# First weight matrix in four loads, identity transposes on PE, and other orders at the start, at the layers' border and inside each layer of a two-layer hybrid encoder

## The chip, the core and the metric

One core of one Trainium2 chip runs the whole program. The metric is the device time of one execution in microseconds. PE is the matrix engine (PEld its weight loads), DVE the vector engine, ACT the scalar engine, POOL the GpSimd engine, SP the engine that here only issues loads and stores.

## The reference

Two encoder layers over 256 tokens of width 1024, all in float32. Each layer is a mixing sublayer, a mixture of experts, and a per-layer embedding, each followed by a LayerNorm of `alpha*h + sublayer(h)`. Cut to what matters here:

```python
def mixing_sublayer(h, cos, sin, w_in, ...):
    u = h @ w_in                                    # (256, 1024) @ (1024, 8720)
    z, xbc, dt_raw, q, k, v, pu, gate_logits = _split(u, IN_SIZES)
    y_ssd = ssd_mixer(z, xbc, dt_raw, ...)          # convolution over xbc, chunked scan
    y_att = swa_sink_attention(q, k, v, sinks, cos, sin)   # rotary q and k, window 128
    y_pool = multiscale_pool(pu, pool_w, pool_scale)
    merged = sum(sigmoid(gate_i) * (y_i @ w_branch[i]))
    return merged @ w_out

h = x
for i in range(2):
    h = layer_norm(alpha * h + mixing_sublayer(h, ...), ln1_g[i], ln1_b[i])
    h = layer_norm(alpha * h + hierarchical_moe(h, ...), ln2_g[i], ln2_b[i])
    ple = (p[i] @ ple_w_proj[i]) * sigmoid(h @ ple_w_gate[i])
    h = layer_norm(alpha * h + ple, ln3_g[i], ln3_b[i])
```

## The kernel before

**Tiles.** The 256 tokens are two tiles of 128 (`t` is 0 or 1); the residual stream `h` stays in SBUF, tokens on partitions. A product needs `h` with features on partitions, so PE transposes it (`transposes`, L629 to L637, 8 transposes of 128x128 a tile, into two banks, "halves" `j`), ACT copies a half out as `hT` rounded to float32r (`evict_split`), and DVE writes what the rounding left off, `hT_lo` (`transposed_remainder`, L1757 to L1762).

**Weights.** All weight matrices go through a ring of three slots of 2 MB (`ring`; `UNITS` lists them in order, `q0, q1, kv, pu0, pu1, xbc0, ...`). SP issues the two 1 MB loads of a unit when `unit_free` says that the unit two before it has had its first product (L570). A unit is worked in four pieces of 128x1024: ACT rounds a piece into `weight_hi` (four buffers; `q0`, `out0` and `ple_gate0` have their own, `early_hi` and `late_hi`), DVE, or POOL for the few that `remainder_on_pool` names (L106), subtracts it from the weight in place (`weight_lo`), and PE then makes three products for each 128 rows, lo*hi, hi*hi and hi*lo (`product`, L639 to L647; `features`, L709 to L726, for the matrices whose output has features on partitions). One piece and one tile of tokens are six products of 128x512.

**Order.** There is no scheduler: each engine's order is the order in which its function is written, and engines meet through counting semaphores. `taken(name)` waits until a PSUM bank has been evicted, `split(unit, i)` until a piece's remainder is there, `free` until a bank can be written.

**The start (layer 0).** SP loads 80 KB of constants (the identity among them), `x`'s tile 0, and `q0`; ACT issues `x`'s tile 1. DVE computes the rotary angles, ACT their sines (L1247 to L1250), then the loads of the other constants are issued. POOL waits for its one remainder of `q0`, and then for `params_free`, which DVE counts up behind the sines, before it issues twelve small parameter loads (L1632 to L1660). PE transposes tile 0 and runs `q0` by `tokens_in_turn` (L675), tile 1's transposes behind piece 2.

**The layers' border.** The last gate of a layer, `pg0` and `pg1`, and `q0`, `q1` of the next run by `tokens_by_tile` (L694): tile 0 with both matrices, then tile 1. `second_tile` (L811) puts tile 1's transposes behind `q1`'s piece 1 of tile 0 and `q0`'s piece 0 of tile 1. DVE meanwhile forms the gated residual (`embedded`, L2238), normalises it (`normalised`, L2045), and makes remainders, in the order of L2247 to L2281. `rope` (L1725) rotates a tile of q and frees its bank; the four rotations and the remainders of `kv` and `pu0` stand in L1771 to L1780.

**Inside a layer.** `qk_transposes` (L728) transposes the rotated q and k, twelve a tile into banks 5 to 7, behind `pu1`; `scores(1)` (L738) stands ahead of the fourth convolution matrix, in banks 4 to 7, which `mixed` used before it.

## Time and profile before

| what | value |
|---|---|
| median of 3 runs | 1124.15 us (1123.93 to 1127.14) |
| the profiled execution's own time | 1121.37 us |
| its span, first to last instruction | 1119.6 us |
| busy: PE, DVE, ACT, POOL | 1071.0, 890.0, 659.6, 94.0 us |
| mean granted clock of PE | 0.987 |
| loaded from HBM | 227.43 MB, 204 GB/s over the span |

The profile is of one execution. In a timeline row the first number is the start, the second the time from the start of the group's first to the end of its last instruction, and in brackets stands how long the engine was idle before it and what ended that. Starts of products follow each other more closely than their durations say, since they are pipelined. A granted clock of 1.00 is 2.4 GHz and 0.50 is 1.2 GHz.

### The profile page before, as it was taken

The page shows a single profiled execution, that of the slowest core. Times are in us where ns is not written, and L with a number is a line of the kernel's source. Part 1 is how long each engine was busy: PE and PEld are TensorE (multiplying, and loading weights), DVE is VectorE, ACT ScalarE, POOL GpSimd, SP SyncE. Part 2 cuts the span into 40 slices and gives each one's busy share as a digit, 9 for nine tenths or more (in the row PEclk, how much of TensorE's full clock was granted, in tenths as well). Part 3 has the DMA queues.
Part 4 walks back from the last instruction along what each step waited for, and adds up shares of the span by engine and source line. Part 5 has one row for each costly group of instructions (what it writes and reads, how often), then busy time and mean ns, then how long its engine had stood idle before and what let it go on. Part 6 is the DMA issues. An engine that isn't in the chain of part 4 may idle for free.

```text
span 1119.6 us, 14278 instructions
## 1 busy us (share of the span) xinstructions
PE 1071.0 (96%) x5466; PEld 849.2 (76%) x5466; DVE 890.0 (79%) x1249; ACT 659.6 (59%) x885; POOL 94.0 (8%) x81
## 2 busy tenths in 40 slices
PE   4999999999999999999998999999999999999996
PEld 3889987788877666766776898778888777776765
DVE  4757898967976889988886388988778867999987
ACT  4354376665653777877433445766655547777853
POOL 3000000342000000001120000004410000000010
PEclk9999999999999999999899999999999999999998
DMA  8652464444443689996465433634445445999942
GB/s 301 200 175 89 142 226 150 151 151 141 173 150 116 237 328 368 365 363 253 155 181 194 151 114 112 247 116 133 148 163 186 152 188 188 361 368 366 371 153 75
DMA packets 79273, 229.49 MB, mean 205 GB/s; under 512 B 6304, under 2 KB 8736, under 8 KB 66912
## 3 DMA queue, kind: packets, MB, share of 16 engines
q1 hardware_dynamic: 76224, 219.90, 53.9%
q0 software_dynamic: 2688, 7.17, 2.2%
q10 hardware_dynamic: 288, 1.43, 0.3%
q8 instruction: 48, 0.79, 0.3%
q14 instruction: 25, 0.20, 0.1%
HBM read 227.43 MB, written 1.05 MB: 204 GB/s over the span
## 4 chain that ended last, share of the span: by engine, by line
PE 85%; DVE 6%; DMA 5%; ACT 2%; issue 1%; SPq 0%; DVEq 0%
PE bank L643 22%; PE bank L644 21%; PE bank L647 21%; DMA ring<-in_exp_w_up 3%; PE bank L718 3%; PE bank L724 3%; PE bank L721 3%; DVE weight_lo L1750 1%; DMA ring<-in_ple_w_gate 1%; PE bank L636 1%; ACT weight_hi L1269 1%; PE bank L854 1%; PE bank L933 1%; PE bank L1054 1%; DMA ring<-in_w_in 1%
## 5 line engine op out<-in xcount | busy, mean ns | idle before, releaser
L1269 ACT ACTIVATE weight_hi<-ring 128x1024 fp32r<-128x1024 f32 x384 | 394.9, 1056 | 297.5 <-PE bank L644 180.3
L1750 DVE TENSOR_TENSOR weight_lo<-ring,weight_hi 128x1024 fp32r<-128x1024 f32 x374 | 451.3, 1245 | 131.9 <-ACT weight_hi L1269 126.5
L647 PE MATMUL bank<-weight_lo,hT 128*128 128x512 f32 x544 | 216.1, 397 | 0.0
L643 PE MATMUL bank<-weight_hi,hT_lo 128*128 128x512 f32 x448 | 182.0, 406 | 7.0 <-issue 4.2
L644 PE MATMUL bank<-weight_hi,hT 128*128 128x512 f32 x448 | 178.6, 399 | 0.0
L647 PEld LDWEIGHTS bank<-weight_lo,hT 128*128 128x128 f32 x544 | 103.9, 191 | 25.3
L643 PE MATMUL bank<-weight_hi,hS_lo 128*96 128x512 f32 x256 | 103.3, 404 | 3.4 <-DVE weight_lo L1750 2.0
L643 PEld LDWEIGHTS bank<-weight_hi,hT_lo 128*128 128x128 f32 x448 | 84.8, 189 | 28.3 <-issue 8.5
L644 PE MATMUL bank<-weight_hi,hS 128*96 128x512 f32 x256 | 101.0, 395 | 0.0
L644 PEld LDWEIGHTS bank<-weight_hi,hT 128*128 128x128 f32 x448 | 84.9, 190 | 18.5
L647 PE MATMUL bank<-weight_lo,hS 128*96 128x512 f32 x240 | 94.3, 393 | 0.0
L718 PE MATMUL bank<-hT_lo,weight_hi 128*128 128x256 f32 x256 | 73.6, 287 | 0.0
L724 PE MATMUL bank<-hT,weight_lo 128*128 128x256 f32 x256 | 72.3, 282 | 0.0
L721 PE MATMUL bank<-hT,weight_hi 128*128 128x256 f32 x256 | 72.2, 282 | 0.0
L1665 POOL TENSOR_TENSOR uT_split<-cst,rt 128x512 fp32r<-128x512 f32 x16 | 26.3, 1644 | 413.9 <-PE bank L779 358.1
L643 PEld LDWEIGHTS bank<-weight_hi,hS_lo 128*96 128x96 f32 x256 | 42.2, 165 | 24.2 <-issue 6.3
L644 PEld LDWEIGHTS bank<-weight_hi,hS 128*96 128x96 f32 x256 | 41.4, 162 | 14.2
L647 PEld LDWEIGHTS bank<-weight_lo,hS 128*96 128x96 f32 x240 | 38.8, 162 | 16.2
L644 PE MATMUL bank<-weight_hi,poolT 128*128 128x512 f32 x128 | 50.6, 395 | 0.0
L643 PE MATMUL bank<-weight_hi,uT_split 128*96 128x512 f32 x128 | 50.5, 394 | 0.0
L647 PE MATMUL bank<-weight_lo,poolT 128*128 128x512 f32 x128 | 50.5, 394 | 0.0
L644 PE MATMUL bank<-weight_hi,uT_split 128*96 128x512 f32 x128 | 50.4, 394 | 0.0
(305 smaller groups left out, 1854.0 us busy)
## 6 DMA issues: line engine op xcount, KB each, us to landing
ring<-in_w_in SPq DMA_DIRECT2D x68, 1024.0 KB, 7.5
ring<-in_exp_w_gate SPq DMA_DIRECT2D x32, 1024.0 KB, 4.8
ring<-in_exp_w_up SPq DMA_DIRECT2D x32, 1024.0 KB, 7.1
...
```

Of the source, the lines that this page charges most:

```text
L636: last = tr(ps((name, t, j))[:, i * P:(i + 1) * P], src[:, t, f:f + P], ident)
L643: start = mm(out_, reduced(al), reduced(bh), start=first, stop=False)
L644: middle = mm(out_, reduced(ah), reduced(bh), start=False, stop=False)
L647: return start, mm(out_, reduced(ah), reduced(bl), start=False, stop=last)
L718: start = mm(o, reduced(hi[:, k, :]), reduced(hT_lo[:, k, :]), start=k == 0, stop=False)
L721: middle = mm(o, reduced(hi[:, k, :]), reduced(hT[:, k, :]), start=False, stop=False)
L724: last = mm(o, reduced(lo[:, k, :]), reduced(hT[:, k, :]), start=False, stop=k == KT - 1)
L854: last = mm(ps(("mixed", j))[:, i * SEQ:(i + 1) * SEQ], w[:, j, k, i * P:(i + 1) * P], pooled[:, 2 * j + k, :], start=k == 0, stop=k == 1)
L933: last = mm(ps(("y", n))[:, r * SSD_P:(r + 1) * SSD_P], E[:, n % 2, r, :], xdt[:, c, hd * SSD_P:(hd + 1) * SSD_P], start=True, stop=True)
L1269: nc.scalar.activation(reduced(hi), whole, ACT.Copy).then_inc(piece_rounded, 1)
L1665: last = nc.gpsimd.tensor_tensor(reduced(dst[:, n % 2, :]).rearrange("p (r l) -> p r l", r=SSD_R), upto.unsqueeze(1).broadcast_to([P, SSD_ ...
L1750: V.tensor_tensor(reduced(lo), whole, hi, ALU.subtract).then_inc(remainder_ready["dve"], 1)
```

## The change

1. **The first matrix in four loads.** `q0` is loaded in four pieces of 512 KB, each with its own semaphore, and ACT rounds a piece when it has landed. `x`'s tile 1 goes on SP's queue between pieces 1 and 2, no longer on ACT's.
2. **Identity transposes.** PE starts with eight transposes of the identity as soon as the identity is there, and makes sixteen more behind tile 0's transposes. Their results are not used.
3. **Start orders.** Tile 0's halves are evicted around piece 0's rounding; tile 1's transposes come behind piece 1; the angles move on DVE from the front to behind tile 1's operands, the sines on ACT behind `q1`, the other constants' load behind `kv`. `params_free` is counted up at the start, and POOL's remainder of `q0` (both layers) goes to DVE, so POOL's parameter loads are issued first thing, and in layer 1 right behind the last LayerNorm's parameters.
4. **The border.** DVE's order between `normalised(2, 0)` and the second tile's operands is another one, and `kv`'s remainders stand behind the third rotation and not the second in layer 1.
5. **Inside a layer.** `qk_transposes` go behind pieces 1 and 3 of `pu1`, `scores(1)` between the two halves of `xbc3`; ACT's evictions follow.
6. **The end.** The output is stored in four parts of 256 KB, not two of 512 KB.

```diff
@@ -105,7 +105,7 @@
-    return {("q", 0): (3,), ("ple_gate", 0): (3,), ("ple_gate", 1): (0,)}.get(unit, ())
+    return {("ple_gate", 0): (3,), ("ple_gate", 1): (0,)}.get(unit, ())
...
@@ -559,8 +561,16 @@
         def _(sp):
-            sp.dma_start(cst[:, 0:NFIRST], consts[:, 0:NFIRST]).then_inc(start_loads[0], 16)
+            sp.dma_start(cst[:, 0:NFIRST], consts[:, 0:NFIRST]).then_inc(ident_loaded, 16)
             sp.dma_start(h[:, 0, :], x[0, 0:P, :]).then_inc(start_loads[0], 16)
+            first = w_in[0].rearrange("(k p) n -> p k n", p=P)[:, :, COL_Q:COL_Q + HALF]
+            for i in range(PIECES):
+                ks = slice(2 * i, 2 * i + 2)
+                sp.dma_start(ring[:, 0, :].rearrange("p (k n) -> p k n", k=KT)[:, ks, :],
+                             first[:, ks, :]).then_inc(first_pieces[i], 16)
+                if i == 1:
+                    sp.dma_start(h[:, 1, :], x[0, P:2 * P, :]).then_inc(start_loads[1], 16)
+            sp.sem_inc(unit_full[0], 16 * UNIT_DMAS)
             for L in range(DEPTH):
...
@@ -598,13 +608,15 @@
                             pairs.append((dst[:, i * D:(i + 1) * D], ple_proj[L, i * P:(i + 1) * P, :]))
-                    for d, s in pairs:
+                    for d, s in pairs if L + u else ():
                         sp.dma_start(d, s).then_inc(unit_full[u % RING], 16)
...
             for t in range(TT):
-                sp.wait_ge(h_ready, 12 * DEPTH + 2 * t + 2)
-                sp.dma_start(out[0, t * P:(t + 1) * P, :], h[:, t, :]).then_inc(stored, 16)
-            sp.wait_ge(stored, 32)
+                for j in range(2):
+                    cols = slice(j * HALF, (j + 1) * HALF)
+                    sp.wait_ge(h_ready, 12 * DEPTH + 2 * t + j + 1)
+                    sp.dma_start(out[0, t * P:(t + 1) * P, cols], h[:, t, cols]).then_inc(stored, 16)
+            sp.wait_ge(stored, 64)
...
@@ -618,8 +630,15 @@
                 pe.sem_inc(bank_free[b], 1)
-            pe.wait_ge(start_loads[0], 32)
-            pe.wait_ge(start_loads[1], 16)
+            pe.wait_ge(ident_loaded, 16)
+            def warm(count):
+                for _ in range(count):
+                    tr(ps(("q0", 0))[:, 0:P], ident, ident)
+            warm(8)
+            pe.wait_ge(start_loads[0], 16)
             for L in range(DEPTH):
...
@@ -679,14 +698,14 @@
                     for t in range(TT):
-                        if operand is not None:
-                            pe.wait_ge(*taken((operand[0], t, 1), L))
                         pe.wait_ge(*free((name, t), L))
                         for i in range(PIECES):
+                            if operand is not None and i % 2 == 0:
+                                pe.wait_ge(*taken((operand[0], t, i // 2), L))
                             if t == 0:
...
                             token_piece(name, unit, t, i, lhs)
-                            if operand is not None and t == 0 and i == 2:
+                            if operand is not None and t == 0 and i == 1:
                                 operand[1](1)
...
@@ -706,7 +725,7 @@
-                def features(name, unit):
+                def features(name, unit, then=None):
...
@@ -724,6 +743,8 @@
                         done(last, (name, b))
+                        if b == 0 and then is not None:
+                            then()
...
@@ -804,8 +825,15 @@
                 h2 = (hT, hT_lo)
+                def first_transposes(t):
+                    if t == 1:
+                        pe.wait_ge(start_loads[1], 16)
+                    h_transposed("hT1", t, 0)
+                    if t == 0:
+                        warm(16)
                 if L == 0:
-                    tokens_in_turn("q0", ("q", 0), h2, ("hT1", lambda t: h_transposed("hT1", t, 0)))
+                    tokens_in_turn("q0", ("q", 0), h2, ("hT1", first_transposes))
                     tokens("q1", ("q", 1), h2)
...
@@ -817,14 +845,12 @@
                 tokens("pu0", ("pu", 0), h2)
-                tokens("pu1", ("pu", 1), h2)
+                tokens("pu1", ("pu", 1), h2, lambda i: qk_transposes(i // 2) if i % 2 else None)
...
                 done(tr(ps("vec")[:, 0:VEC_ROWS], vecrows[0:VEC_ROWS, :], ident[0:VEC_ROWS, 0:VEC_ROWS]), "vec")
-                for t in range(TT):
-                    qk_transposes(t)
                 features("xbc0", ("xbc", 0))
...
@@ -856,8 +882,7 @@
                     done(last, ("mixed", j))
-                scores(1)
-                features("xbc3", ("xbc", 3))
+                features("xbc3", ("xbc", 3), lambda: scores(1))
...
@@ -1242,12 +1267,6 @@
-            act.dma_start(h[:, 1, :], x[0, P:2 * P, :]).then_inc(start_loads[1], 16)
-            act.wait_ge(angles_ready, 1)
-            nc.scalar.activation(sinT[:], ang[:, 2], ACT.Sin)
-            nc.scalar.activation(cosT[:], ang[:, 3], ACT.Sin).then_inc(sines_done, 1)
-            act.dma_start(cst[:, NFIRST:NCONST], consts[:, NFIRST:NCONST]).then_inc(const_loaded, 16)
             for L in range(DEPTH):
...
@@ -1320,18 +1339,28 @@
                 if L == 0:
-                    rounding(("q", 0), (0,))
-                    evict_split("hT1", hT, 0)
-                    rounding(("q", 0), (1, 2, 3))
+                    evict_split("hT1", hT, 0, (0,))
+                    for i in range(PIECES):
+                        act.wait_ge(first_pieces[i], 16)
+                        rounding(("q", 0), (i,))
+                        if i == 0:
+                            evict_split("hT1", hT, 0, (1,))
                     evict_split("hT1", hT, 1)
                     rounding(("q", 1))
+                    act.wait_ge(angles_ready, 1)
+                    nc.scalar.activation(sinT[:], ang[:, 2], ACT.Sin)
+                    nc.scalar.activation(cosT[:], ang[:, 3], ACT.Sin).then_inc(sines_done, 1)
                 rounding(("kv", 0))
+                if L == 0:
+                    act.dma_start(cst[:, NFIRST:NCONST], consts[:, NFIRST:NCONST]).then_inc(const_loaded, 16)
                 rounding(("pu", 0))
...
                 evict_pair("pu0", 0, xtok, ACT.Copy)
-                rounding(("xbc", 0))
-                evict_pair("pu1", 1, xtok, ACT.Copy)
+                rounding(("xbc", 0), (0, 1))
                 for t in range(TT):
+                    if t == 1:
+                        rounding(("xbc", 0), (2, 3))
+                        evict_pair("pu1", 1, xtok, ACT.Copy)
                     for j in range(2):
...
@@ -1625,10 +1654,6 @@
-                if L:
-                    pool.wait_ge(h_ready, L * 12 + 2)
-                    pool.sem_inc(passed_wait, 1)
-                remainders(("q", 0))
                 pool.wait_ge(params_free, L + 1)
...
@@ -1697,28 +1722,6 @@
             dve.sem_inc(h_ready, 4)
-            for t in range(TT):
-                dve.wait_ge(start_loads[t], 32 - 16 * t)
-            dve.wait_ge(pos_loaded, 16)
...
-            for t in range(TT):
...
-            dve.wait_ge(sines_done, 1)
-            lk(V.tensor_scalar(nsinT[:], sinT[:], -1.0, None, ALU.mult))
             dve.sem_inc(params_free, 1)
...
@@ -1761,12 +1764,39 @@
+                def angles():
+                    for t in range(TT):
+                        dve.wait_ge(start_loads[t], 16)
+                    dve.wait_ge(ident_loaded, 16)
+                    dve.wait_ge(pos_loaded, 16)
...
+                    for t in range(TT):
...
                 if L == 0:
+                    transposed_remainder("hT1", hT, hT_lo, 0, (0,))
                     remainders(("q", 0), (0,))
-                    transposed_remainder("hT1", hT, hT_lo, 0)
-                    remainders(("q", 0), (1, 2))
+                    transposed_remainder("hT1", hT, hT_lo, 0, (1,))
+                    remainders(("q", 0), (1, 2, 3))
                     transposed_remainder("hT1", hT, hT_lo, 1)
+                    angles()
                     remainders(("q", 1))
+                    dve.wait_ge(sines_done, 1)
+                    lk(V.tensor_scalar(nsinT[:], sinT[:], -1.0, None, ALU.mult))
...
@@ -1776,8 +1806,9 @@
                     dve.wait_ge(*taken(name, L))
-                    if step % 2 == 1:
-                        remainders(("kv", 0) if step == 1 else ("pu", 0))
+                    if step == L + 1:
+                        remainders(("kv", 0))
+                remainders(("pu", 0))
                 V.memset(xin[:, :, :, 0:3], 0.0)
...
@@ -2235,13 +2266,15 @@
                     remainders(("ple_gate", 0), (0, 1, 2))
-                def embedded(t, j):
+                def embedded(t, j, then=None):
...
                     lk(V.scalar_tensor_tensor(out=d, in0=d, scalar=ALPHA, in1=g, op0=ALU.mult, op1=ALU.add))
+                    if then is not None:
+                        then()
                     return half_moments(t, j)
...
@@ -2263,22 +2296,25 @@
                 normalised(2, 0)
-                if more:
-                    transposed_remainder("hT1", hT, hT_lo, 0, (0,))
-                    remainders(("q", 0), (1,), L + 1)
-                    transposed_remainder("hT1", hT, hT_lo, 0, (1,))
-                    remainders(("q", 0), (2,), L + 1)
+                if not more:
+                    embedded(1, 0)
+                    moments(1, embedded(1, 1))
+                    normalised(2, 1)
+                    continue
                 embedded(1, 0)
-                moments(1, embedded(1, 1))
-                if more:
-                    remainders(("q", 1), (0, 1), L + 1)
+                remainders(("q", 0), (1,), L + 1)
+                transposed_remainder("hT1", hT, hT_lo, 0, (0,))
+                remainders(("q", 0), (2,), L + 1)
+                transposed_remainder("hT1", hT, hT_lo, 0, (1,))
+                remainders(("q", 0), (3,), L + 1)
+                remainders(("q", 1), (0,), L + 1)
+                moments(1, embedded(1, 1, lambda: remainders(("q", 1), (1,), L + 1)))
+                remainders(("q", 1), (2,), L + 1)
                 normalised(2, 1, (0,))
-                if more:
-                    remainders(("q", 1), (2, 3), L + 1)
-                    transposed_remainder("hT1", hT, hT_lo, 1, (0,))
+                remainders(("q", 1), (3,), L + 1)
+                transposed_remainder("hT1", hT, hT_lo, 1, (0,))
                 normalised(2, 1, (1,))
-                if more:
-                    transposed_remainder("hT1", hT, hT_lo, 1, (1,))
+                transposed_remainder("hT1", hT, hT_lo, 1, (1,))
...
```

What the orders become, as rows in program order of one engine (line, operation, out<-in, shape, xcount of equal neighbours). **PE at the start**, before and then with the change; L636 is L655 with the change, and the first products of `q0` are L643, L644, L647, which become L662, L663, L666:

```order
L636 MATMUL bank<-cst,h 128x128 x8
L643 MATMUL bank<-early_hi,hT_lo 128x512
L644 MATMUL bank<-early_hi,hT 128x512
L647 MATMUL bank<-weight_lo,hT 128x512
```

```order
L638 MATMUL bank<-cst 128x128 x8
L655 MATMUL bank<-cst,h 128x128 x8
L638 MATMUL bank<-cst 128x128 x16
L662 MATMUL bank<-early_hi,hT_lo 128x512
L663 MATMUL bank<-early_hi,hT 128x512
L666 MATMUL bank<-weight_lo,hT 128x512
```

Twenty-four transposes of the identity stand before and behind tile 0's eight.

**DVE at the border**, from the end of tile 0's normalisation to tile 1's first operand half. Before (L2055 ends tile 0's normalisation; L1761 is an operand half, L1750 a remainder, L2242, L2244 and L2036 one half of the gated residual, L2053 with L2055 one normalised half):

```order
L2055 SCALAR_TENSOR_TENSOR h<-h,rstd,lnp 128x512
L1761 TENSOR_TENSOR hT_lo<-bank,hT 128x4x128
L1750 TENSOR_TENSOR weight_lo<-ring,early_hi 128x1024
L1761 TENSOR_TENSOR hT_lo<-bank,hT 128x4x128
L1750 TENSOR_TENSOR weight_lo<-ring,early_hi 128x1024
L2242 TENSOR_TENSOR G<-G,xtok 128x512
L2244 SCALAR_TENSOR_TENSOR h<-h,G 128x512
L2036 BN_STATS stats<-h 128x6
L2242 TENSOR_TENSOR G<-G,xtok 128x512
L2244 SCALAR_TENSOR_TENSOR h<-h,G 128x512
L2036 BN_STATS stats<-h 128x6
L2042 BN_AGGR mv<-stats 128x2
```

With the change (L2273, L2275, L2067 are the residual half, L1753 a remainder, L1764 an operand half):

```order
L2086 SCALAR_TENSOR_TENSOR h<-h,rstd,lnp 128x512
L2273 TENSOR_TENSOR G<-G,xtok 128x512
L2275 SCALAR_TENSOR_TENSOR h<-h,G 128x512
L2067 BN_STATS stats<-h 128x6
L1753 TENSOR_TENSOR weight_lo<-ring,early_hi 128x1024
L1764 TENSOR_TENSOR hT_lo<-bank,hT 128x4x128
L1753 TENSOR_TENSOR weight_lo<-ring,early_hi 128x1024
L1764 TENSOR_TENSOR hT_lo<-bank,hT 128x4x128
L1753 TENSOR_TENSOR weight_lo<-ring,early_hi 128x1024
L1753 TENSOR_TENSOR weight_lo<-ring,weight_hi 128x1024
L2273 TENSOR_TENSOR G<-G,xtok 128x512
L2275 SCALAR_TENSOR_TENSOR h<-h,G 128x512
```

One residual half moved to the front of the operand halves, and remainders of `q0` (piece 3) and `q1` (piece 0) stand ahead of the other.

## Rows read from the trace of the kernel before

**Rows 1.** The page, busy time, share of the span and instructions of each engine:

```profile
PE 1071.0 (96%) x5466; PEld 849.2 (76%) x5466; DVE 890.0 (79%) x1249; ACT 659.6 (59%) x885; POOL 94.0 (8%) x81
```

**Rows 2.** Timeline of PE at the start: start, length, then as above:

```profile
6.20 1.97 PE L636 MATMUL bank<-cst,h 128*128 128x128 f32 x8 [6.20 <-DMA h<-in_x]
16.43 0.80 PE L643 MATMUL bank<-early_hi,hT_lo 128*128 128x512 f32 x1 [8.27 <-DVE hT_lo L1761]
...
19.54 0.40 PE L644 MATMUL bank<-early_hi,hT 128*128 128x512 f32 x1
...
21.85 0.40 PE L647 MATMUL bank<-weight_lo,hT 128*128 128x512 f32 x1
...
30.36 0.40 PE L643 MATMUL bank<-weight_hi,hT_lo 128*128 128x512 f32 x1
```

**Rows 3.** Timeline of PE around three restarts, two at the layers' border:

```profile
532.89 1.11 PE L636 MATMUL bank<-cst,h 128*128 128x128 f32 x4 [2.98 <-DVE h L2055]
...
535.47 0.77 PE L643 MATMUL bank<-late_hi,hT_lo 128*128 128x512 f32 x1
...
538.47 0.40 PE L644 MATMUL bank<-late_hi,hT 128*128 128x512 f32 x1
...
569.54 0.76 PE L643 MATMUL bank<-weight_hi,hT_lo 128*128 128x512 f32 x1 [2.75 <-DVE weight_lo L1750]
...
573.74 0.60 PE L636 MATMUL bank<-cst,h 128*128 128x128 f32 x4
...
593.21 0.77 PE L643 MATMUL bank<-weight_hi,hT_lo 128*128 128x512 f32 x1 [4.21 <-issue]
```

**Rows 4.** Waits of PE: who for whom, us in total, times, longest:

```profile
PE bank L756 <- DVE poolT_lo L1864: 2.3, 2, 1.1
PE bank L734 <- ACT qkT L1241: 2.1, 2, 1.1
```

**Rows 5.** DMA: POOL's queue in 0 to 30; stretches with clock, DMA share, GB/s last:

```profile
q0 software_dynamic: 539, 0.80, 13.6%
...
10.00:12.00 2.00, 0.00 (x0) 0.00 (x0) 0.81 (x4) 0.40 (x2) 0.00 (x0) 1.00 1.05 401
...
568.00:570.00 2.00, 0.46 (x1) 0.49 (x2) 1.97 (x4) 0.77 (x2) 0.00 (x0) 0.76 0.87 126
```

**Rows 6.** Timelines of ACT and of DVE at the start:

```profile
12.86 1.06 ACT L1269 ACTIVATE early_hi<-ring 128x1024 fp32r<-128x1024 f32 x1 [1.73 <-DMA ring<-in_w_in]
13.82 1.07 ACT L1257 ACTIVATE hT<-bank 128x512 fp32r<-128x512 f32 x2
...
7.47 0.17 DVE L1703 CAST posf<-posi 128x2 f32<-128x2 int32 x1 [7.47 <-DMA posi<-in_positions]
...
10.50 0.20 DVE L1719 TENSOR_SCALAR rt<-rt 128x64 f32<-128x64 f32 x1
...
15.09 1.28 DVE L1761 TENSOR_TENSOR hT_lo<-bank,hT 128x512 fp32r<-128x512 f32 x2
16.29 2.35 DVE L1750 TENSOR_TENSOR weight_lo<-ring,early_hi 128x1024 fp32r<-128x1024 f32 x2
```

**Rows 7.** Timeline of DVE at the layers' border:

```profile
559.97 0.69 DVE L1761 TENSOR_TENSOR hT_lo<-bank,hT 128x512 fp32r<-128x512 f32 x1 [2.86 <-ACT hT L1257]
...
571.29 0.75 DVE L2055 SCALAR_TENSOR_TENSOR h<-h,rstd,lnp 128x512 f32<-128x512 f32 x1
...
591.04 0.68 DVE L1735 TENSOR_TENSOR P<-bank,cosT 128x512 f32<-128x512 f32 x1
```

**Rows 8.** Timelines of PE and DVE around the second scores of layer 0:

```profile
127.32 0.92 PE L756 MATMUL bank<-qkT 64*128 64x192 f32 x8
...
136.08 1.94 DVE L1828 SCALAR_TENSOR_TENSOR p_segs<-bank,cst 128x384 f32<-128x384 f32 x4
...
141.79 4.62 DVE L1750 TENSOR_TENSOR weight_lo<-ring,weight_hi 128x1024 fp32r<-128x1024 f32 x4
```

**Rows 9.** Busy time of PE, PEld, DVE, ACT, POOL in a stretch; clock, DMA share, GB/s:

```profile
120.00:160.00 40.00, 38.85 (x239) 33.53 (x238) 36.90 (x76) 22.23 (x35) 0.00 (x0) 1.00 0.52 174
```

36 lines of the change are left out of this document (19 added, 17 removed).

## The prediction

> **What bounds the kernel now.** I read the page first. PE is busy for 96% of the span [rows 1], and the chain of waits runs through it for most of its length, so the time is PE's work plus its gaps, and a change that leaves the work alone can only win gaps. The waits of PE, then the timelines of each engine around the long ones, say where the gaps are. The first is at the start: eight transposes at 6.20, then nothing until the first product at 16.43, and the second weight matrix begins at 30.36 [rows 2]. Two are at the border of the layers, 2.75 us before 569.54 and 4.21 us before 593.21 [rows 3]; 2.98 us before 532.89 is left as it is. Two kinds occur once in each layer, before the second half of the q, k transposes (2.1 us in both layers together) and before the second scores (2.3 us in both) [rows 4]. The reader is also to see the price behind a gap: products start 0.44 us apart from 16.43 to 19.54 (seven steps) and 0.23 us apart from there to 21.85 (ten steps) [rows 2]; these are the 1.2 and 2.4 GHz levels. The windows view gives a granted clock of 1.00 before the first product [rows 5], so at the very start I go by the spacing and not by that column.
>
> Terms: a piece of a weight is a rounding on ACT of 1.06 us and a remainder on DVE of 1.15 to 1.23 us [rows 6]; one piece times one tile of tokens is six products, 1.4 us at full clock and 2.6 us at half [rows 2].
>
> **The start.** Before, the first product waits for the whole matrix: ACT starts rounding at 12.86, released by the load [rows 6]. By then the loads ahead are 80 KB, both halves of x and 2 MB. In the new order the same bytes stand ahead of piece 3, since x's second half goes in between pieces 1 and 2. So piece 3 lands no earlier than 12.8, unless something else moved, and something did: POOL's twelve parameter loads, which waited behind a remainder and the sines, are now issued from 2 us on. What they moved inside the first 30 us took 13.6% of 16 engines, 4.1 us of all of them [rows 5]. Piece 3 therefore lands between 12.8 (they find room of their own) and 16.9 (all of them ahead). I take 14.3, nearer the lower end, because the two large ones are the last of the twelve and meet only pieces 2 and 3; piece 2 is 512 KB or 1.3 us earlier at the 401 GB/s of the row [rows 5], 13.0. The 882 KB of constants leave this stretch altogether, which pays most of it back before the second matrix: 14.3 plus 2 MB at that rate is 19.5, and I allow one more.
>
> PE: eight identity transposes once the 80 KB are in (about 4.5, an estimate: x, issued behind them, had landed by 6.20), x's first half at 6.2, then sixteen identity transposes. Eight took 1.97 us at half clock, a step of 0.21 [rows 2], so PE is free for products at 11.3; piece 0 is ready by 10.9 (x's two evictions on ACT and remainders on DVE, 0.53 and 0.64 us each [rows 6], lie between). Six products at half clock end at 13.9, piece 1 at 15.4, eight transposes at 15.9, piece 2 (ready at 15.2) at 17.3, piece 3 (ready at 16.6) at 18.7; then 24 products of the second tile, whose operands DVE finishes at 17.9: 24.3. The angles, 3.2 us from 7.47 to 10.50 [rows 6], now stand on DVE between that and the second matrix's remainders: 21.2. Matrix 2 is rounded by 21.6 and its first remainder done at 22.8, so 24.3 stands: **6.1 us gained**. The sixteen transposes cost at most the 0.4 us by which they outlast piece 0. The sine table's load (new on ACT), the sines and the negation come behind the second matrix and in front of a rotation whose bank is needed 8 us later; nothing. The remainder that POOL did is one more on DVE, counted in the above.
>
> Does the filling hold the clock up? At 532.89 transposes ran for 2.6 us directly ahead of the products of 535.47, yet the spacing became short only at 538.47, 3.0 us after the first product; at the start it was 3.1 us after 16.43, with nothing ahead for 8 us [rows 2, 3]. So here transposes did not raise it, and I count the first products at half clock. The Trainium skill, TensorE: Matmul & The Clock Gate, Part 4 (PE-mode transpose), speaks against this part of the change too: transposes do not count as a busy engine. This trace agrees, as far as two restarts can show. By a clock already up, piece 0 would end at 11.9 instead, but pieces 2 and 3 hold PE to 18.0 and the second matrix starts at 23.6: 0.7 us more.
>
> **The border.** DVE idled 2.86 us until 559.97 [rows 7]. The new order puts the first residual half of tile 1 (three instructions of about 0.7 us, like the 0.69 of the row) into that hole, and adds two remainders (the one from POOL and one of the second matrix, 2.3 us) ahead of the normalised half that ended at 572.0 [rows 7]; with half a microsecond for ACT's rounding that half again ends at 572.0. PE gets the second matrix's first piece at 566.8 without the 2.75 us gap, waits 0.2 for its second, ends it at 569.6 and then waits 2.4 us for 572.0 to transpose. So the gap moves rather than goes; PE stood at this place at 573.74 [rows 3], a gain of 1.7, and the clock, which was low after all three gaps of 2.75, 2.98 and 4.21 us [rows 3], takes 1.1 to 1.3 back. I take 0.6, with 2.0 as the other end (clock kept). Then the 4.21 us: the third matrix waited for the bank that the rotation at 591.04 frees [rows 7], and that rotation stood behind four remainders which waited for ACT. It now stands ahead of them: DVE gets to it at about 584, and the third matrix's first remainder is done by 587.2, before PE's 588.2. The gap's 4.2 us go, and with them the slow steps behind it, seven of 0.44 instead of 0.23 as at the start [rows 2], 1.5 us. With the 0.6: **6.3 us**, ends 4.7 and 7.7. POOL's small loads of layer 1 go out before the second matrix's load instead of during it; that can only help there.
>
> **Inside each layer.** The twelve transposes of tile 0 go between two pieces of product, so their banks are evicted while PE multiplies: 1.07 us each layer, **2.1 us** [rows 4]. ACT now rounds two pieces after these evictions; the pieces are needed 8 us later. The second scores go between the halves of the last convolution matrix, 5.8 us later, when poolT_lo is long written: 1.15 each, **2.3 us** [rows 4]. Who waits: DVE's masking of these scores began at 136.08 [rows 8] and they now end at about 135.1, by 48 products of 0.12 us and the scores' 1.9 from 127.32 on. **The end:** the last store is 256 KB instead of 512 KB; of its transfer 0.65 us at 401 GB/s goes: 0.6, ends 0.2 and 0.9.
>
> **Sum:** 6.1 + 6.3 + 2.1 + 2.3 + 0.6 = 17.4 us. The profiled execution took 1121.37 us (span 1119.6) and would take 1104.0. The median of the runs, 1124.15, is 2.8 higher, and I forecast against that: 1106.8. What this kernel's measurement can tell from nothing is about 0.3%, 3.4 us.
>
> **Rivals.**
> - The filling does raise the clock. Against it is the restart at 532.89; for it, that other restarts had fewer transposes ahead. Then 0.7 more: 1106.1, and 1104.8 if the loads are light as well. Chance 0.15.
> - POOL's loads all come ahead of pieces 2 and 3. For it: at 568 to 570 the queues were 0.87 busy and moved 126 GB/s, where 401 was usual [rows 5], with small parameter loads in flight. Piece 3 at 16.9 is ready at 19.2, the second matrix starts at 26.2, a gain of 4.2: 1108.7. The Trainium skill, DMA: Bandwidth & Descriptors (Queues, rings and completion order), says that an engine takes turns between queues packet by packet, which would make it so. No row here shows the turns. Chance 0.15.
> - DVE becomes the bound from 120 to 170, where it is 92% busy [rows 9]. Its chain is untouched by the scores' move while PE arrives 1.15 us earlier; the next matrix's four remainders run from 141.79 [rows 8], the first to 142.9, and PE, which began on it at about 144.7, would now want it at 143.5. If the margin is gone, the 2.3 us (and 2.1 with it) come back as waits of products for weight_lo: 1109.1 to 1111.2. Chance 0.13.
> - The edits do not reach the border's waits (the rotation is late for another reason, or the first gap comes back whole): gain under 11 us, down to nothing measurable: 1113 to 1124. Chance 0.05.
> - Slower: POOL's small packets drag the first loads down. Up to the second matrix 5.3 MB are wanted, and 1.2 MB of POOL's with them; at 126 GB/s that is 51 us, the second matrix starts at 53 instead of 30.4, and less the 11.3 us of the other terms the kernel takes about 1135. It turns slower once the second matrix starts after 41.7, a mean rate below 165 GB/s. Against it: 401 GB/s at 10 to 12 [rows 5] with three queues active. Chance 0.02.
>
> **Numbers.** The forecast keeps 0.50; its own range is 1104 to 1109. From 1102.5 (start 8.1, border 7.7, end 0.9) to 1112 (start 4.2, border 4.7, half of the layers' 4.4) the first four cases are in but for their edges. Faster by over 0.3%: 0.95; within: 0.03; slower: 0.02.
>
> **What would show it.** First product near 11.3 with steps of 0.43 us; second matrix near 24; piece 3's rounding starting near 14.3; no gap before the third matrix of layer 1, and one of 2 to 3 us before its transposes near the border; no gap at the second q, k transposes or the second scores, and DVE's masking not waiting for PE. The forecast is wrong if weight_lo becomes a long wait of the products near 130 us after each layer's start, or if ACT waits for the second matrix beyond 22.

## The result, and the profile after

| | before | after |
|---|---|---|
| times of the runs, median (lowest to highest) | 1126.12 us (1122.93 to 1139.99), 19 runs | 1113.89 us (1107.63 to 1130.89), 19 runs |
| ratio to before | | 0.9895, 95% interval 0.9869 to 0.9921 |
| profiled execution, its span | 1121.37, 1119.6 us | 1121.67, 1119.9 us |

The change gains 11.8 us (8.9 to 14.8) where 17.4 were forecast. The ratios leave disturbed runs out, the medians hold all. The time lies outside the range on record. The profiled execution shows no gain at all, so two questions are open: what the start lost, and what took back the rest in this execution.

The page of the changed kernel, first the busy time by engine [rows 1], then the shares of the chain of waits by engine:

```profile
PE 1078.6 (96%) x5490; PEld 850.9 (76%) x5490; DVE 890.7 (80%) x1251; ACT 660.6 (59%) x886; POOL 88.6 (8%) x79
...
PE 79%; DMA 11%; DVE 6%; ACT 2%; issue 1%; SPq 1%; DVEq 0%
```

PE's waits in the changed kernel (us in total, times, longest):

```profile
PE bank L662 <- DVE weight_lo L1753: 13.8, 13, 3.6
PE bank L655 <- DVE h L2086: 8.1, 5, 3.0
PE bank L662 <- issue: 3.2, 5, 1.6
```

The waits for `qkT` and `poolT_lo` [rows 4] are gone. A new one is first: products wait 13.8 us, in thirteen places, for remainders; 5.2 us of it are two waits at the start (1.59 and 3.57 below), 7.5 us are eight waits from 380 to 530 us, in layer 0's experts. DMA is on the chain with 11%, where it had 5% before.

PE's timeline at the start and at the restarts (start, duration, ..., in brackets the idle time before and its end), against [rows 2, 3]:

```profile
2.74 1.97 PE L638 MATMUL bank<-cst 128*128 128x128 f32 x8 [2.74 <-DMA cst<-in_consts]
4.78 1.97 PE L655 MATMUL bank<-cst,h 128*128 128x128 f32 x8
6.54 2.09 PE L638 MATMUL bank<-cst 128*128 128x128 f32 x16
10.22 0.47 PE L662 MATMUL bank<-early_hi,hT_lo 128*128 128x512 f32 x1 [1.59 <-DVE weight_lo L1753]
...
13.36 1.03 PE L655 MATMUL bank<-cst,h 128*128 128x128 f32 x8
17.96 0.77 PE L662 MATMUL bank<-early_hi,hT_lo 128*128 128x512 f32 x1 [3.57 <-DVE weight_lo L1753]
18.53 0.63 PE L663 MATMUL bank<-early_hi,hT 128*128 128x512 f32 x1
...
23.22 0.63 PE L662 MATMUL bank<-early_hi,hT_lo 128*128 128x512 f32 x1
23.65 0.54 PE L663 MATMUL bank<-early_hi,hT 128*128 128x512 f32 x1
24.03 0.39 PE L666 MATMUL bank<-weight_lo,hT 128*128 128x512 f32 x1
...
29.13 0.40 PE L662 MATMUL bank<-weight_hi,hT_lo 128*128 128x512 f32 x1
...
576.66 0.92 PE L655 MATMUL bank<-cst,h 128*128 128x128 f32 x4 [1.88 <-DVE h L2086]
...
593.38 0.40 PE L662 MATMUL bank<-weight_hi,hT_lo 128*128 128x512 f32 x1
```

The first products come at 10.22, at full clock. Then PE stands 3.57 us before 17.96 and starts again at half clock, until 23.65. The second matrix begins at 29.13, where it began at 30.36 before. At the border the gap of 1.88 us stands before the transposes, and the third matrix has none. ACT's timeline names what PE waited for at 17.96: its products came behind piece 2 of the first matrix (15.50), and piece 3 (18.11) was later still; behind it the windows view of 10 to 12 us, whose last two columns are DMA share and GB/s:

```profile
15.50 1.06 ACT L1288 ACTIVATE early_hi<-ring 128x1024 fp32r<-128x1024 f32 x1 [5.13 <-DMA ring<-in_w_in]
18.11 1.06 ACT L1288 ACTIVATE early_hi<-ring 128x1024 fp32r<-128x1024 f32 x1 [1.55 <-DMA ring<-in_w_in]
...
23.53 3.91 ACT L1288 ACTIVATE weight_hi<-ring 128x1024 fp32r<-128x1024 f32 x4 [3.39 <-DMA ring<-in_w_in]
...
10.00:12.00 2.00, 1.78 (x7) 1.19 (x8) 1.81 (x3) 0.37 (x1) 0.00 (x0) 1.00 0.65 98
```

Piece 3 lands at 18.1 (ACT's rounding starts there, released by the load), and in the stretch where the kernel before moved 401 GB/s [rows 5] this one moves 98.

Where the profiled execution stood against that of before, by the first instruction of each step on PE:

| step | before | after | difference |
|---|---|---|---|
| second matrix, layer 0 | 30.36 | 29.13 | -1.23 |
| output product, layer 0 | 334.72 | 330.33 | -4.39 |
| first expert product, layer 0 | 379.91 | 375.54 | -4.37 |
| transposes behind the experts, layer 0 | 532.89 | 538.54 | +5.65 |
| output product, layer 1 | 886.87 | 884.53 | -2.34 |
| transposes behind the experts, layer 1 | 1082.89 | 1083.35 | +0.46 |

So layer 0's experts take 163.00 us where they took 152.98, and layer 1's 152.92 where they took 150.15. No edit of the change touches them. The other stretches gain what the ends hide: 1.2 us up to the second matrix, 3.2 from there to layer 0's output product, and 8.0 from the transposes behind layer 0's experts to layer 1's output product.

### The profile page after: what moved, and what is told of

It reads as the page before. It is cut to its first block, busy times and chain, and to the rows that moved or that the text cites. A ratio compares the mean times of both kernels' runs of the same rounds, so it can differ in the third digit from the quotient of the medians.

```text
span 1119.9 us, 14340 instructions
## 1 busy us (share of the span) xinstructions
PE 1078.6 (96%) x5490; PEld 850.9 (76%) x5490; DVE 890.7 (80%) x1251; ACT 660.6 (59%) x886; POOL 88.6 (8%) x79
## 4 chain that ended last, share of the span: by engine, by line
PE 79%; DMA 11%; DVE 6%; ACT 2%; issue 1%; SPq 1%; DVEq 0%
PE bank L662 20%; PE bank L663 19%; PE bank L666 19%; DMA ring<-in_exp_w_up 6%; PE bank L737 3%; PE bank L743 3%; PE bank L740 3%; DVE weight_lo L1753 2%; DMA ring<-in_w_in 2%; ACT weight_hi L1288 2%; DMA ring<-in_exp_w_down 2%; DMA ring<-in_ple_w_gate 2%; PE bank L655 1%; PE bank L880 1%; PE bank L958 1%; PE bank L1079 1%
## 5 line engine op out<-in xcount | busy, mean ns | idle before, releaser
L1753 DVE TENSOR_TENSOR weight_lo<-ring,weight_hi 128x1024 fp32r<-128x1024 f32 x374 | 450.1, 1241 | 133.5 <-ACT weight_hi L1288 127.6
L666 PE MATMUL bank<-weight_lo,hT 128*128 128x512 f32 x544 | 215.6, 396 | 0.0
L662 PE MATMUL bank<-weight_hi,hT_lo 128*128 128x512 f32 x448 | 181.3, 405 | 0.6 <-issue 0.6
L663 PE MATMUL bank<-weight_hi,hT 128*128 128x512 f32 x448 | 177.9, 397 | 0.0
L666 PEld LDWEIGHTS bank<-weight_lo,hT 128*128 128x128 f32 x544 | 103.7, 191 | 25.4
L662 PE MATMUL bank<-weight_hi,hS_lo 128*96 128x512 f32 x256 | 103.8, 405 | 7.8 <-DVE weight_lo L1753 6.3
L662 PEld LDWEIGHTS bank<-weight_hi,hT_lo 128*128 128x128 f32 x448 | 84.4, 188 | 22.0 <-issue 2.2
L663 PE MATMUL bank<-weight_hi,hS 128*96 128x512 f32 x256 | 100.8, 394 | 0.0
L663 PEld LDWEIGHTS bank<-weight_hi,hT 128*128 128x128 f32 x448 | 84.4, 188 | 18.5
L666 PE MATMUL bank<-weight_lo,hS 128*96 128x512 f32 x240 | 94.3, 393 | 0.0
L662 PEld LDWEIGHTS bank<-weight_hi,hS_lo 128*96 128x96 f32 x256 | 42.0, 164 | 31.9 <-issue 11.7
L662 PE MATMUL bank<-weight_hi,uT_split 128*96 128x512 f32 x128 | 50.9, 398 | 2.9 <-DVE weight_lo L1753 2.3
L663 PEld LDWEIGHTS bank<-weight_hi,hS 128*96 128x96 f32 x256 | 41.3, 161 | 13.7
L666 PEld LDWEIGHTS bank<-weight_lo,hS 128*96 128x96 f32 x240 | 38.7, 161 | 16.4
L663 PE MATMUL bank<-weight_hi,poolT 128*128 128x512 f32 x128 | 50.6, 396 | 0.0
L666 PE MATMUL bank<-weight_lo,poolT 128*128 128x512 f32 x128 | 50.4, 394 | 0.0
L663 PE MATMUL bank<-weight_hi,uT_split 128*96 128x512 f32 x128 | 50.3, 393 | 0.0
```

What stands on the lines that cost most here:

```text
L662: start = mm(out_, reduced(al), reduced(bh), start=first, stop=False)
L663: middle = mm(out_, reduced(ah), reduced(bh), start=False, stop=False)
L666: return start, mm(out_, reduced(ah), reduced(bl), start=False, stop=last)
L1753: V.tensor_tensor(reduced(lo), whole, hi, ALU.subtract).then_inc(remainder_ready["dve"], 1)
```

## The experiments

Each ratio is to the kernel before on the same chip. "Experts" is the time from layer 0's first expert product to the transposes behind the last, in the profiled execution.

### The loads at the start

Theory 1 was that POOL's parameter loads did it; the rival, that the four pieces do it by themselves.

**loads_late**
```diff
-            dve.sem_inc(params_free, 1)
-            dve.sem_inc(lnp_free, 1)
             for L in range(DEPTH):
...
                     lk(V.tensor_scalar(nsinT[:], sinT[:], -1.0, None, ALU.mult))
+                    dve.sem_inc(params_free, 1)
+                    dve.sem_inc(lnp_free, 1)
```


> The changed kernel, but the twelve parameter loads of POOL's queue wait until the sines are made, as they did before the change. Theory 1: these loads took the first matrix's place, so that piece 2 landed near 15.5 and piece 3 at 18.1 us and TensorE stood still for 3.57 us at half clock behind it. Then here piece 3 lands near 14.3, TensorE has no wait over 1 us between its first product and q1, q1 starts near 23.5 to 24.5 instead of 29.13, and the time is 4.5 to 6 us below the changed kernel's. Rival 2: four pieces and x1 on one queue land late by themselves. Then piece 3 lands at 17 or later, q1 starts after 28, and the time is within 1.5 us of the changed kernel's. In both, the part from q1 on is as in the changed kernel.

Ratio 0.9816 (0.9785 to 0.9847), median 1106.87 us of 6. ACT's timeline of it, then PE's second matrix:

```profile
11.49 1.06 ACT L1288 ACTIVATE early_hi<-ring 128x1024 fp32r<-128x1024 f32 x1 [1.44 <-DMA ring<-in_w_in]
12.86 1.07 ACT L1288 ACTIVATE early_hi<-ring 128x1024 fp32r<-128x1024 f32 x1 [0.30 <-DMA ring<-in_w_in]
...
22.41 0.40 PE L662 MATMUL bank<-weight_hi,hT_lo 128*128 128x512 f32 x1
```

Piece 3 lands 5.2 us sooner and the second matrix starts 6.7 us sooner, earlier than expected (12.86 for 14.3, 22.41 for 23.5 to 24.5). Theory 1 stands, the rival falls. The median is 7.0 us below the changed kernel's, where 4.5 to 6 were expected.

**lnp_late** holds back only the two loads of 512 KB, **small_late** only the ten small ones:
```diff
             dve.sem_inc(params_free, 1)
-            dve.sem_inc(lnp_free, 1)
...
+                    dve.sem_inc(lnp_free, 1)
```
```diff
-            dve.sem_inc(params_free, 1)
             dve.sem_inc(lnp_free, 1)
...
+                if L == 0:
+                    norm_rows()
                 pool.wait_ge(params_free, L + 1)
...
+                    dve.sem_inc(params_free, 1)
```
(`norm_rows` issues the two large loads.)

> The changed kernel, with only the two loads of the first norm's rows (512 KB each) held back; the ten small ones stay at the start. Of theory 1, form a (bytes: 1 MB at some 400 GB/s is 2.6 us of all engines, the small ones 0.2 us): piece 3 lands near 15.3, q1 starts near 25, and nearly all of loads_late's gain is here. Form b (the small packets clog the engines, as in the stretch 10 to 12 with a DMA share of 0.65 at 98 GB/s): piece 3 lands after 17 and q1 starts after 27.5. Rival 2: no difference from the changed kernel.

> The changed kernel, with the ten small parameter loads (rows of 64 bytes and the like) held back until the sines are made, and only the first norm's two broadcasts of 512 KB at the start: the mirror image of lnp_late. If the small packets clog the engines: the stretch 10 to 12 moves over 300 GB/s, piece 3 lands near 15 (12.9 of loads_late and up to 2.6 for the 1 MB of the two), q1 starts at 22.5 to 25 and the time is that of loads_late to 2 us. If any load of POOL's queue does it, whatever its size: piece 3 lands after 17 and q1 starts after 27.5, as in lnp_late (29.29).

| | loads at the start | piece 3 rounded from | second matrix | ratio (interval) |
|---|---|---|---|---|
| changed kernel | all twelve | 18.11 | 29.13 | 0.9895 (0.9869 to 0.9921) |
| lnp_late | ten small | 17.07 | 29.29 | 0.9893 (0.9839 to 0.9947) |
| small_late | two large | 15.53 | 25.04 | 0.985 (0.9797 to 0.9904) |
| loads_late | none | 12.86 | 22.41 | 0.9816 (0.9785 to 0.9847) |

Form b holds: at the second matrix the small ones do it. The two large ones cost 2.6 us, what 1 MB takes at 401 GB/s; the ten small ones, under 0.1 MB, cost 6.9 at the second matrix by themselves, and with them the large ones add nothing there. Piece 3 alone is 4.2 us later for the small ones (17.07), 2.7 for the large ones (15.53) and 5.2 for all; the rest up to the second matrix comes with half clock, at which thirteen products run behind PE's wait in the changed kernel (0.43 apart and not 0.23, 2.6 us). The DMA queues of 8 to 12 us (packets, MB, share of 16 engines), in the changed kernel and then in loads_late:

```profile
q0 software_dynamic: 175, 0.05, 55.1%
q1 hardware_dynamic: 263, 0.72, 47.2%
```

```profile
q1 hardware_dynamic: 737, 1.61, 103.7%
```

In 4 us of 16 engines (64 us) the 175 software packets took 35.3 us, 0.20 us each; the packets of loads_late's stretch, 2.2 KB in the mean, took 0.090. The mean hides two kinds: of the 175 packets in the trace, 76 of 512 bytes took 0.45 us each, 33.9 us in all, and 93 of 4 bytes took 0.009. Size alone does not explain the 0.45, as other packets of 512 bytes on this queue, at 7.1 to 7.8 us, took 0.027. Of the ten loads, four have rows of 512 bytes, five spread a row of 64 bytes over all 128 partitions and one a row of 16 bytes; which of them cost the time was not tried. The Trainium skill, DMA: Bandwidth & Descriptors (Rules for kernel authors), says that transfers under 64 KB are mostly overhead and should be made one. These rows agree, and here a neighbour paid: ten loads of 2 to 32 KB kept engines from a load of megabytes.

### The identity transposes

**no_warm** takes them out of the changed kernel, **ll_no_warm** out of loads_late:
```diff
-            warm(8)
...
-                    if t == 0:
-                        warm(16)
```


> The changed kernel without the 24 transposes of the identity. Theory 1 with the clock: the transposes raised the clock (the 16 ran at one in 0.13 us, the products of pieces 0 and 1 at 0.23 us a step), but the products then waited for piece 2 and the clock fell again, so that 13 products ran at 0.43 us. Without them the first twelve products run at 0.43, end near 17.5 just as piece 2 is there, and the clock is up by then: q1 starts at 26.5 to 29.1, so no loss, perhaps 2 us gained. Rival 3: the transposes are worth their place even so: q1 starts after 29.5 and the time is over 0.5 us above the changed kernel's. My recorded forecast (the transposes do nothing to the clock): the same start to 0.3 us.

> Both edits: parameter loads late and no transposes of the identity. If the pieces arrive in time (theory 1), the first products run at half clock from 10.2 to 15.5 and q1 starts near 24.3, as the forecast had it for the start, 0 to 1.5 us behind loads_late. Rival 2: q1 starts at 27 or later.

PE's first product in no_warm:

```profile
10.51 0.77 PE L661 MATMUL bank<-early_hi,hT_lo 128*128 128x512 f32 x1 [3.73 <-DVE weight_lo L1750]
```

It runs at half clock, where the changed kernel's (0.47) does not: the transposes raised the clock. The second matrix starts at 28.79 in no_warm (29.13 with them), although its piece 3 was rounded only from 18.97: the wait for piece 2 took what they gained, and a little more. Ratio 0.9878 (0.9844 to 0.9912), no different from the changed kernel's. With the loads out of the way they are worth 2.4 us at the second matrix (22.41 against 24.79), yet ll_no_warm's ratio is 0.9808 (0.9779 to 0.9838), median 1105.27, no worse than loads_late's. Both once more:

> loads_late once more, for its scatter and a second trace. Its first twelve products ran 2.38 us sooner than ll_no_warm's (q1 at 22.41 against 24.79), yet the medians were 1106.87 and 1105.27. Theory 5: the identity transposes' 2.4 us are real and lie under chance later (the experts' course, the router's jitter of 1 to 3 us): then over all runs of both calls the lowest and the median are 1 to 3 us below ll_no_warm's. Rival: what the start gains here is given back at a fixed place later in this kernel (the stretch from layer 1's output products to its experts, 47.50 against 44.86): then both times stay equal and the second trace shows 47.5 there again. Experts of layer 0: 153 to 156 us, or the slow course of 163 to 165.

> ll_no_warm once more beside loads_late_b: median 1104 to 1107, q1 at 24.8, experts of layer 0 at 153 to 156 us unless the slow course is chance for this kernel too (then 163 to 165 in this or other executions, and runs above 1113).

loads_late_b: 0.9789 (0.9745 to 0.9833), 1105.68 us, second matrix at 22.36, experts 167.20 us; its times fall apart into four of 1102.08 to 1105.68 and three of 1118.16 to 1123.82. ll_no_warm_b: 0.9814 (0.9776 to 0.9851), 1105.81 us (1103.82 to 1111.94), second matrix at 23.95, experts 153.22. Theory 5 is borne out by half. It asked for the lowest time and the median of both runs together to be 1 to 3 us below ll_no_warm's: the lowest is (1102.08 against 1103.82), the median is not (1106.76 against 1105.77). The rival's 47.50 us did not come again (45.92). What holds loads_late's median up is its upper group, whose profiled member is slow in the experts.

### The border and the inner parts, undone one at a time

All three start from ll_no_warm. **kv_back** and **inner_back**:
```diff
-                    if step == L + 1:
-                        remainders(("kv", 0))
-                remainders(("pu", 0))
+                    if step % 2 == 1:
+                        remainders(("kv", 0) if step == 1 else ("pu", 0))
...
-                tokens("pu1", ("pu", 1), h2, lambda i: qk_transposes(i // 2) if i % 2 else None)
+                tokens("pu1", ("pu", 1), h2)
...
-                features("xbc3", ("xbc", 3), lambda: scores(1))
+                scores(1)
+                features("xbc3", ("xbc", 3))
```
(the first piece is kv_back's, the rest inner_back's, which also has `qk_transposes` behind the vector transpose and ACT's old order); **dve_order_back** has DVE's order at the end of layer 0 as before:
```diff
-                embedded(1, 0)
-                remainders(("q", 0), (1,), L + 1)
                 transposed_remainder("hT1", hT, hT_lo, 0, (0,))
-                remainders(("q", 0), (2,), L + 1)
+                remainders(("q", 0), (1,), L + 1)
                 transposed_remainder("hT1", hT, hT_lo, 0, (1,))
-                remainders(("q", 0), (3,), L + 1)
-                remainders(("q", 1), (0,), L + 1)
-                moments(1, embedded(1, 1, lambda: remainders(("q", 1), (1,), L + 1)))
-                remainders(("q", 1), (2,), L + 1)
+                remainders(("q", 0), (2, 3), L + 1)
+                embedded(1, 0)
+                moments(1, embedded(1, 1))
+                remainders(("q", 1), (0, 1), L + 1)
```

> ll_no_warm with one part of the border undone: VectorE makes the kv remainders after the second, not the third step of layer 1, and pu's after the fourth, as before the change. By the forecast the wait of 4.21 us ahead of kv and some 1.5 us of slow steps behind it come back: border stretch (last transposes of layer 0 to the vector transpose of layer 1) 97 to 98 us instead of 91.98, time 5 to 6 us above ll_no_warm's. Rival: the gain at the border came from the order of q0 and q1 at the layer's end, and the kv step is worth under 2 us.

> ll_no_warm with the q, k transposes and the second scores back at their old places, ScalarE's order too. By the forecast 1.07 and 1.15 us come back in each layer, 4.4 us in all: time 4 to 5 us above ll_no_warm's, waits for qkT and poolT_lo in the list again with 2.1 and 2.3 us. Rival: between products they only displaced other work, and the time is within 1 us.

> ll_no_warm with VectorE's order at the end of layer 0 as before the change (all of q0's remainders ahead of tile 1's embedding, q1's pieces in pairs), its fourth q0 remainder still on VectorE. By the forecast this order was worth 0.6 us (0 to 2.0), and with the fourth piece ahead of the embedding at most 1.3 us more: border stretch 92.5 to 94 us instead of 91.98, time 0.5 to 2 us above. Rival: the order is what carries the border; the stretch is 96 us or more.

kv_back: 0.9852 (0.9805 to 0.9899), 1111.72 us, 6.4 above ll_no_warm's median and by the ratios 5.0 above; border stretch 97.15 us, 5.2 above. Its PE timeline has the old gap to the hundredth:

```profile
586.07 0.77 PE L661 MATMUL bank<-weight_hi,hT_lo 128*128 128x512 f32 x1 [4.21 <-issue]
```

inner_back: 0.987 (0.9822 to 0.9917), 1113.86 us, 8.6 above (7.0 by the ratios), more than the 4 to 5 expected though the intervals leave room; its timeline has the two old waits again, and from the second matrix to layer 0's output product it takes 2.2 us more (304.49 against 302.32):

```profile
72.15 1.54 PE L754 MATMUL bank<-cst,G 128*128 128x128 f32 x12 [1.07 <-ACT qkT L1266]
...
123.75 0.92 PE L776 MATMUL bank<-qkT 64*128 64x192 f32 x8 [1.15 <-DVE poolT_lo L1893]
```

dve_order_back: 0.9872 (0.9821 to 0.9923), 1111.62 us of four runs (1107.32 to 1116.28), border stretch 93.90 us: 1.9 more, in the expected band. The stretch scatters by itself: 90.9 to 92.5 us in the fourteen traces with all of the changes to the border and inside the layers, 95.4 to 97.6 in the three of the kernel before (before_pad with them). The time is 6 above, where 0.5 to 2 were expected, with a wide interval.

### The experts' slow course

**after_again** and **before_again** are the two kernels, unchanged.

> The changed kernel once more, unchanged, for one look. Layer 0's expert products took 163.00 us in its profiled execution, 152.98 before the change, and 153.4 to 155.5 in three of the four experiments so far. Theory 4: the expert stretch has a fast and a slow course from execution to execution, and the changed kernel's scatter (1107.6 to 1130.9) is this: then this look gives either about 153 to 156 us and a time near 1109 to 1112, or again 163 and near 1121; the rest of the trace stands to 1 us. Rival: the slow course belongs to this kernel's order, and comes with every execution.

> The kernel before once more, unchanged, for one look: if the slow course of the experts is a matter of the chip and not of the change, it can be seen here too (layer 0's experts 152.98 us in the first trace; six of its nineteen times lay above 1131, eight above the rest). One look either shows it (some 163, a time near 1132) or leaves it open; all other stretches within 1 us of the first trace.

after_again: experts 164.45 us, 1122.07 us. before_again: 153.40, 1124.68. What the slow course is shows in the median time from issue to landing of the loads in 380 to 530 us (the last column), of the changed kernel and then of before, and in windows of the changed kernel:

```profile
ring<-in_exp_w_up SPq DMA_DIRECT2D x13, 1024.0 KB, 9.2
```

```profile
ring<-in_exp_w_up SPq DMA_DIRECT2D x14, 1024.0 KB, 7.1
```

```profile
409.00:409.25 0.25, 0.25 (x2) 0.16 (x1) 0.25 (x1) 0.25 (x2) 0.00 (x0) 1.00 0.02 0
409.25:409.50 0.25, 0.25 (x2) 0.16 (x1) 0.25 (x1) 0.25 (x3) 0.00 (x0) 1.00 0.11 33
...
409.75:410.00 0.25, 0.25 (x3) 0.18 (x2) 0.25 (x2) 0.25 (x1) 0.00 (x0) 1.00 0.00 0
```

These loads land 2 us later (9.2 for 7.1; the other two kinds 6.6 for 4.8 and 6.8 for 6.3), the ring's next slot comes free late, and between loads the queues stand empty (share 0.02 and 0.00, where before it was 0.92 to 0.96 over 400 to 480). The packets themselves are no slower: from 400 to 520 us one of 8 KB takes 0.337 us in the changed kernel and 0.341 before. Of the profiled executions so far, five of the six with the 24 transposes had it and none of the eight without. Is it the transposes' work, or their number at the head of PE's stream? **pad_tiny** cuts the 24 transposes of loads_late to 8 columns; **warm_big** makes 2 and 4 float32 products in place of loads_late's 8 and 16 transposes (12 instructions on PE); **before_pad** puts 24 of 8 columns behind tile 0's transposes of the kernel before; **after_big** is warm_big's edit in the changed kernel.
```diff
-                    tr(ps(("q0", 0))[:, 0:P], ident, ident)
+                    tr(ps(("q0", 0))[:, 0:8], ident[0:8, :], ident[0:8, 0:8])
...
-                    tr(ps(("q0", 0))[:, 0:P], ident, ident)
+                    mm(ps(("q0", 0))[:, 0:P], ident, ident, start=True, stop=True)
...
-            warm(8)
+            warm(2)
...
-                        warm(16)
+                        warm(4)
```
(the first piece is pad_tiny's, the rest warm_big's)

> loads_late with the 24 identity transposes cut from 128 to 8 columns each: as many instructions, almost no work. If the number of instructions ahead brings the slow course of layer 0's experts (163 to 167 us): it shows here as often as in loads_late (4 of 13 times above 1118), whereas first products run at half clock and q1 starts near 24.8. If the activity brings it, or nothing of the kernel: times as ll_no_warm's, 1104 to 1112, experts 153 to 156.

> loads_late with the 8 and 16 identity transposes replaced by 2 and 4 plain products of the identity with itself in float32. As an estimate from the trace, the 16 transposes took 1.91 us; if a plain float32 product of 128 columns takes some four transposes, the clock is up at the first product as in loads_late (steps 0.23, q1 near 22.4). If the number of instructions brings the slow course: none here, times 1101 to 1106. If the activity brings it: about one time in three above 1115.

> pad_tiny once more, for the count: the same two courses and readings as there.

> warm_big once more, for the count: the same two courses and readings as there.

> The kernel before, with 24 identity transposes of 8 columns in TensorE's idle time behind tile 0's transposes, and nothing else. If so many instructions more ahead of the rest bring the slow course of layer 0's experts (7 of 8 traced executions of kernels with 24 such, 165.85 and 165.38 us in pad_tiny's, against none of 10 without): here experts at 163 to 167 instead of 152.98 and 153.40, the traced time near 1133, the start the same to 0.5 us, median of the times a few us above before. If it was chance, or belongs to the changed order as well: 153, and the time of before to 1 us.

> The changed kernel itself, parameter loads at the start and all, with its 8 and 16 transposes replaced by 2 and 4 float32 products (12 instructions in place of 24). If the number of instructions brings the slow course: experts of layer 0 at 151 to 156 us, q1 near 29.1 as in the changed kernel (28.8 to 29.6), the traced time near 1110, the median 2 to 4 us below its 1113.89 and few times above 1118. If not: 163 us again, and eight of nineteen near 1121.

| profiled execution | 24 transposes at the head | experts, us | ratio of its runs (interval) |
|---|---|---|---|
| pad_tiny, pad_tiny_b | yes | 165.85, 165.38 | 0.989 (0.9858 to 0.9921), 0.9823 (0.9796 to 0.985) |
| before_pad | yes | 163.85 | 0.9985 (0.9953 to 1.0018) |
| small_late, lnp_late | yes | 165.46, 163.30 | above |
| loads_late | yes | 155.50 | above |
| warm_big, warm_big_b | no | 150.78, 151.80 | 0.9825 (0.9781 to 0.9869), 0.9828 (0.9792 to 0.9864) |
| after_big | no | 152.24 | 0.99 (0.9844 to 0.9956) |
| no_warm, ll_no_warm | no | 153.36, 155.41 | above |
| kv_back, inner_back, dve_order_back | no | 153.02, 153.00, 153.13 | above |

In profiled executions the slow course goes with the 24 transposes: with them eight of nine take 163 us or more (the changed kernel, after_again and loads_late_b with those of the table; loads_late does not); without them none of eleven does (the table's, the kernel before, before_again, ll_no_warm_b). Their work is not what does it: pad_tiny's first product ran at half clock (0.77), its second matrix came at 24.77, and its experts were slow. Whether it is their number is not shown, as warm_big changes the kind of instruction with the number, and 12 transposes or 24 products were not tried.

The timed runs do not single out the number either. Times over 10 us above the lowest of their run:

| at PE's head | sets of runs | all times | without the profiled executions |
|---|---|---|---|
| 24 transposes | 8 | 24 of 67 | 17 of 59 |
| 12 instructions (warm_big, warm_big_b, after_big) | 3 | 5 of 18 | 5 of 15 |
| none, changed kernels | 6 | 0 of 30 | 0 of 24 |
| none, the kernel before | the 19 of the result | 1 of 19 | 1 of 19 |

So 12 instructions are not to be told from 24 here, and both lie above none. By its times warm_big met the reading "activity" of its expectation (two of six above 1115), warm_big_b did not (none), and after_big had two of six above 1118 where few were expected. pad_tiny and pad_tiny_b had four of thirteen above 1118, like loads_late. before_pad's median lies below that of before on the same chip (1123.47 against 1125.82), where a few us above it were expected. And with 24 transposes seven of eight profiled executions lie in the upper group against 17 of 59 others, so that profiling itself, or being the first execution, may have a part; no run settles it. In what way instructions at the start go with late loads 370 us on stays open.

after_big shows something else, at the start of PE's timeline:

```profile
10.18 0.76 PE L662 MATMUL bank<-early_hi,hT_lo 128*128 128x512 f32 x1 [1.97 <-DVE weight_lo L1753]
...
18.07 0.47 PE L662 MATMUL bank<-early_hi,hT_lo 128*128 128x512 f32 x1 [2.62 <-DVE weight_lo L1753]
```

Its pieces land as late as the changed kernel's (piece 3 rounded from 18.34), its first products run at half clock and end later, PE's wait is 2.62 us and not 3.57, and behind it the clock is up. The second matrix starts at 27.78, below the 28.8 expected and 1.35 us before the changed kernel's: while POOL's loads hold the pieces back, the 24 transposes cost time at the start, by this pair of traces. The length of the wait alone does not decide it: no_warm's products start at half clock again behind a wait of 1.92 us. The 1.35 us are part of what separates after_big's median, 1110.24, from the changed kernel's, 3.7 above; the ratios do not differ.

No ratio is clearly below those of loads_late, ll_no_warm and warm_big and of their repetitions: 1105 to 1107 us, faster than both kernels compared here.

## Why the prediction was off

- **The start, 6.1 us forecast, 1.2 measured.** This is the step that failed: the price of POOL's loads in the term for the start. The forecast put piece 3 at 14.3 (12.8 to 16.9) and it landed at 18.1, beyond its late end; that end counted POOL's loads by the time their packets had taken in the first 30 us (4.1 us of all engines), and they delayed the piece by 5.2. Without these loads piece 3 lands at 12.9, the early end. The reason for the lower end, that "the two large ones are the last", missed the ten small ones, which delay the piece more (4.2 us) than the large ones (2.7). The rival of POOL's loads had the right mechanism and was mis-sized too: with piece 3 at 16.9 it had the second matrix at 26.2, a gain of 4.2. The measured 29.13 is 2.9 later, 1.2 by the piece and 1.7 more behind it, where thirteen products ran at half clock after PE's wait of 3.57 us. One of the two signs that the forecast named against itself came: ACT waited 3.39 us for the second matrix, until 23.53, beyond 22.
- **The clock at the start.** "Transposes did not raise it" is refuted: the sixteen took 2.09 us, eight cold ones 1.97, and the first products ran 0.23 us apart. In the changed kernel it gained nothing, as PE fell idle and slow again; against after_big it lost 1.35 us. Given room it is worth 1.6 to 2.4 us at the second matrix, where the rival counted 0.7. Of the two restarts the step was read from, one had eight transposes ahead [rows 3] and the other none for 8 us; the first products here had 32.
- **The border, 6.3 forecast.** The stretch from the transposes behind layer 0's experts to layer 1's vector transpose went from 95.42 to 91.06 us, with q, k transposes now in front of its end (2.6 us: in layer 0 the second matrix to that transpose took 44.81 and now 47.41), so 7.0 are gained; kv_back gives 5.2 of it (5.7 forecast), dve_order_back 1.9 (0.6 forecast, ends 0 and 2.0), each read in a stretch that scatters by 1.6 us. The gap before tile 1's transposes is 1.88, forecast 2.4. This term held.
- **Inside the layers, 4.4 forecast.** The waits are gone in full; undone, 1.07 and 1.15 us return in layer 0 and the list has both kinds twice. Less the 2.6 us of transposes that moved, the stretches around them are 3.2 us shorter in layer 0 and 1.0 in layer 1, 4.2 together. DVE did not become the bound: no wait for `weight_lo` stands near 130 us.
- **The end, 0.6 forecast.** From the last wait of PE to the end of the span 35.26 us before, 35.10 after. Too small to be told from chance.
- **The sum.** 17.4 less the 4.9 of the start is 12.5; measured 11.8 (8.9 to 14.8). That they agree so well is luck in part, as the measured figure also holds what the experts' slow course costs in some executions, which no row separates. loads_late takes the 1106.8 us of the forecast, by luck too: its start gains 8.0 us and not 6.1. The forecast's early end was added wrongly: 8.1, 7.7, 4.4 and 0.9 are 21.1 us, which gives 1103 and not 1102.5; it decides nothing.
- **In no term and no rival:** the experts' slow course, 10.0 us in layer 0 and 2.8 in layer 1 of the profiled execution.
